# A transformer trunk on one core: six weight slots and row pairs per partition in the expert stages, and a first modulation computed by two engines

## The edit

Expert stages: two more raw slots are laid over the tile `act_hi` (16 KB per partition), so that the ring of raw slots has six there (the high and low parts still have four). A partition now takes two neighbouring rows of the weight, one run of 8 KB. The contraction rows are therefore paired differently, and the transposes of tokens and hidden rows read their columns with a stride of two elements. Opening: of the eight chunks every second one is no longer multiplied on VectorE but goes to TensorE as the moving operand, with a column of c broadcast as weights; a last matmul against ones adds VectorE's part. The sum stands on all 128 partitions, the bias is loaded broadcast, and the store and the reload of those four rows fall away.

```diff
+MOE_RING = 6
...
         AH = sb("act_hi", [P, KD, T], F32R)
+        RAW_AH = nc.alloc_sbuf_tensor_at("w_raw_more", [P, MOE_RING - RING, 2048], F32, offset=ah_at)
         AL = sb("act_lo", [P, KD, T], F32R)
...
-        ROWS0 = SC[0:1, 8448:8448 + 4 * 512]
+        BIAS0 = sc(8448, 2048)
...
         def moe_arrived(layer, n0, slot):
-            at = C_MOE0 // RING
-            return at if layer == 0 else n0 * (MOE_CHUNKS // RING) + (at + [7, 5, 4, 0][slot])
+            at = C_MOE0 // RING if slot < RING else 0
+            if layer == 0:
+                return at
+            return n0 * (MOE_CHUNKS // MOE_RING) + (at + [7, 5, 4, 0, 0, 0][slot])
...
+        def raw_slot(s):
+
+            return RAW[:, s, :] if s < RING else RAW_AH[:, s - RING, :]
...
             if n == 0:
-                hold(pool, row_out, 64)
+                return
...
             if t == 0:
-                dve.wait_ge(mod_in, 48 * (n + 1))
+                dve.wait_ge(mod_in, 48 * n + 16)
...
+        def first_ada_dve(dve, o, q):
+
+            slot = 2 * q % RING
+            dve.wait_ge(raw_arrived[slot], 16 * (2 * q // RING + 1))
+            if q >= 2:
+                dve.wait_ge(ada_ps, q - 1)
+            for k in range(4):
+                w, s = RAW[:, slot, k * 512:(k + 1) * 512], cT[:, k:k + 1]
+                if k == 0:
+                    o.step(dve.tensor_scalar(ACC1[q % 2], w, s, None, ALU.mult))
+                else:
+                    o.step(dve.scalar_tensor_tensor(ACC1[q % 2], w, s, ACC1[q % 2], ALU.mult, ALU.add))
+            dve.sem_inc(pre_dve, 1)
+            dve.sem_inc(ada_ready, 1)
+
+        def first_ada_pe(pe, q):
+
+            slot = (2 * q + 1) % RING
+            pe.wait_ge(raw_arrived[slot], 16 * ((2 * q + 1) // RING + 1))
+            for k in range(4):
+                last = nc.tensor.matmul(AUX[:, q, :], cT[:, 4 + k:5 + k].to_broadcast([P, P]), RAW[:, slot, k * 512:(k + 1) * 512],
+                                        start=(k == 0), stop=False)
+            last.then_inc(pre_pe, 1)
+            pe.wait_ge(ada_ready, q + 1)
+            nc.tensor.matmul(AUX[:, q, :], ONES[:, 0:1].to_broadcast([P, P]), ACC1[q % 2], start=False, stop=True).then_inc(ada_ps, 1)
+
+        def first_ada_row(dve, o, q):
+
+            v = norm_views(0)
+            half = v["B" if q < 2 else "S"][:, (q % 2) * 512:(q % 2 + 1) * 512]
+            dve.wait_ge(ada_ps, q + 1)
+            if q == 0:
+                dve.wait_ge(bias_in, 64)
+            o.step(dve.tensor_tensor(half, AUX[:, q, :], BIAS0[:, q * 512:(q + 1) * 512], ALU.add))
+            dve.sem_inc(row_ready, 1)
...
-        def expert_chunk(sp, layer, what, q, expert, used):
+        def expert_chunk(sp, layer, what, q, expert, slot, used):
 
             src = io[W_OF[what]][layer:layer + 1, ds(expert, 1), q * 256:(q + 1) * 256, :]
-            load_chunk(sp, q, src.rearrange("o e (k p) n -> p (o e k) n", p=P), 2, used)
+            load_chunk(sp, slot, src.rearrange("o e (p k) n -> p (o e k) n", k=2), 2, used)
...
             for i in range(8):
-                used = c0 + (i + 1)
+                used = c0 + (i + 1) if i < RING else c0 + (i - 1) if i >= MOE_RING else None
+                if i == RING:
+                    sp.wait_ge(picked, 2 * layer + 2)
                 if layer == 1 and i < RING:
                     used = c0 + 4
                     if i == 1:
                         sp.wait_ge(out_free, 3)
                     if i == 3:
                         sp.wait_ge(x_done, X_DONE[4])
-                expert_chunk(sp, layer, ["gate", "up"][i // 4], i % 4, 0, used)
+                expert_chunk(sp, layer, ["gate", "up"][i // 4], i % 4, 0, i % MOE_RING, used)
...
             C = b * MOE_CHUNKS + (c0 - 4)
             for i in range(8):
-                expert_chunk(sp, layer, ["gate", "up"][i // 4], i % 4, expert, C + (i + 1))
+                expert_chunk(sp, layer, ["gate", "up"][i // 4], i % 4, expert, (i + 2) % MOE_RING, C + (i - 1))
             for i in range(4):
-                expert_chunk(sp, layer, "down", i, before, C + (8 + i + 1))
+                expert_chunk(sp, layer, "down", i, before, (8 + i + 2) % MOE_RING, C + (8 + i - 1))
...
+        def by_pair(rows):
+
+            return rows.rearrange("q (m p k) -> q m k p", p=P, k=2)
...
-                last = nc.tensor.transpose(AUX[:, 2 + k // 4, (k % 4) * P:(k % 4 + 1) * P], XR[:, k * P:(k + 1) * P], ident)
+                last = nc.tensor.transpose(AUX[:, 2 + k // 4, (k % 4) * P:(k % 4 + 1) * P], by_pair(XR)[:, k // 2, k % 2, :], ident)
...
-                last = nc.tensor.transpose(AUX[:, 2 + k // 4, (k % 4) * P:(k % 4 + 1) * P], HID[:, k * P:(k + 1) * P], ident)
+                last = nc.tensor.transpose(AUX[:, 2 + k // 4, (k % 4) * P:(k % 4 + 1) * P], by_pair(HID)[:, k // 2, k % 2, :], ident)
...
             S = b * MOE_CHUNKS + (s0 - 4 + j)
-            return j % RING, b * 3 + (moe_arrived(layer, n0, j % RING) + j // RING), S
+            slot = (j - 4) % MOE_RING
+            return slot, b * 2 + (moe_arrived(layer, n0, slot) + (j - 4) // MOE_RING + 1), S
 
         def block_hi(act, layer, n0, s0, b, j):
             slot, arrived, S = block_at(layer, n0, s0, b, j)
-            split_hi(act, slot, slot, arrived, free_steps(S))
+            split_hi(act, slot, j % RING, arrived, free_steps(S))
...
+                if m >= RING:
+                    sp.wait_ge(pre_pe if m % 2 else pre_dve, m // 2 - 1)
+                load_chunk(sp, m % RING, k_rows(io["ada_w"][0:1, :, q * 512:(q + 1) * 512], 4, m % 2), 4, None)
...
-            for q in range(4):
-                pool.dma_start(ROWS0[:, q * 512:(q + 1) * 512], io["ada_b"][0:1, q * 512:(q + 1) * 512]).then_inc(bias_in, 16)
-            for q in range(4):
-                hold(pool, row_ready, q + 1)
-                pool.dma_start(ada_rows[q:q + 1, :], ROWS0[:, q * 512:(q + 1) * 512]).then_inc(row_out, 16)
             norm_pool(pool, 0)
+            pool.dma_start(BIAS0, io["ada_b"][0:1, 0:2048].broadcast_to([P, 2048])).then_inc(bias_in, 64)
+            hold(pool, row_ready, 4)
...
+            pe.wait_ge(cact_done, 1)
             for q in range(4):
-                ada_sum(pe, q, q % 2)
+                first_ada_pe(pe, q)
+            pe.wait_ge(row_ready, 4)
             for t in range(TT):
                 norm_pe(pe, 0, t)
...
-                ada_acc(dve, o, q, q % 2, [(2 * q) % RING, (2 * q + 1) % RING], [(2 * q) // RING + 1, (2 * q + 1) // RING + 1])
+                first_ada_dve(dve, o, q)
                 if q:
-                    ada_row(dve, q - 1)
-            ada_row(dve, 3)
+                    first_ada_row(dve, o, q - 1)
+            first_ada_row(dve, o, 3)
+            dve.sem_inc(raw_used, PRE_CHUNKS)
```

More of the change, by code:

```diff
@@ L95, in build_trunk @@
     with ctx:
+        ah_at = (nc.sbuf_base + 31) // 32 * 32
         AH = sb("act_hi", [P, KD, T], F32R)
+        RAW_AH = nc.alloc_sbuf_tensor_at("w_raw_more", [P, MOE_RING - RING, 2048], F32, offset=ah_at)
         AL = sb("act_lo", [P, KD, T], F32R)
@@ L148, in build_trunk @@
         slot_ids = [nc.dram_tensor(f"slot_ids{i}", (Y_BLOCKS * P, 1), I32, kind="Internal").ap() for i in range(2)]
-        raw_arrived = [sem(f"raw_arrived{s}") for s in range(RING)]
+        raw_arrived = [sem(f"raw_arrived{s}") for s in range(MOE_RING)]
         raw_used = sem("raw_used")
@@ L161, in build_trunk @@
         cact_done, ada_ready, ada_ps = sem("cact_done"), sem("ada_ready"), sem("ada_ps")
+        pre_dve, pre_pe = sem("pre_dve"), sem("pre_pe")
         row_ready, row_out = sem("row_ready"), sem("row_out")
@@ L251, in load_chunk @@
                 eng.sem_inc(sp_held, 1)
-            eng.dma_start(RAW[:, slot, :].rearrange("p (k n) -> p k n", k=kt), src).then_inc(raw_arrived[slot], 16)
+            eng.dma_start(raw_slot(slot).rearrange("p (k n) -> p k n", k=kt), src).then_inc(raw_arrived[slot], 16)
         def split_hi(eng, rslot, wslot, arrived, steps):
@@ L257, in split_hi @@
                 eng.wait_ge(pe_steps, steps)
-            eng.activation(WH[:, wslot, :], RAW[:, rslot, :], ACT.Copy).then_inc(hi_done, 1)
+            eng.activation(WH[:, wslot, :], raw_slot(rslot), ACT.Copy).then_inc(hi_done, 1)
         def split_lo(eng, rslot, wslot, arrived, steps, hi):
@@ L264, in split_lo @@
             eng.wait_ge(hi_done, hi)
-            eng.tensor_tensor(WL[:, wslot, :], RAW[:, rslot, :], WH[:, wslot, :].bitcast(F32),
+            eng.tensor_tensor(WL[:, wslot, :], raw_slot(rslot), WH[:, wslot, :].bitcast(F32),
                               ALU.subtract).then_inc(raw_used, 1)
@@ L378, in ada_acc @@
                     if m == 0 and k == 0:
-                        if not isinstance(q, int) or q >= 2:
-                            dve.wait_ge(ada_ps, q + (-1))
+                        dve.wait_ge(ada_ps, q + (-1))
                         o.step(dve.tensor_scalar(ACC1[buf], w, s, None, ALU.mult))
@@ L392, in ada_row @@
         def ada_row(dve, q):
```

(41 more changed lines are left out.)

## The program it belongs to

```python
c_act = jax.nn.silu(c)
sh1, sc1, g1, sh2, sc2, g2 = jnp.split(c_act @ ada_w[layer] + ada_b[layer], 6, axis=-1)
h = _modulate(_rmsnorm(x, norm_mix[layer]), sh1, sc1)      # h * (1 + scale) + shift
x = x + g1 * mixer(h)                                       # retention, then differential attention
h = _modulate(_rmsnorm(x, norm_ffn[layer]), sh2, sc2)
# experts: top-1 of 4 groups, top-2 of its 4 experts; tokens sorted into blocks of 128 per expert
def expert_block(args):
    xi, e = args                                            # xi: 128 tokens x 1024
    hid = jax.nn.silu(xi @ w1[e]) * (xi @ w3[e])            # w1, w3, w2: 1024 x 1024 each
    return hid @ w2[e]
```

## The kernel as it stood

| | |
|---|---|
| Timed, median of 3 | 2372.66 us (2372.15 to 2382.66) |
| Profiled execution, own time | 2369.24 us |
| Its span | 2367.6 us |
| TensorE busy | 2059.2 us, 87% |
| VectorE busy | 1736.0 us, 73% |
| ScalarE busy | 1274.4 us, 54% |
| Chain that ended last | PE 44%, DMA 22%, DVE 18%, issue 7%, ACT 6% |
| Of it, loads of expert weights (`w_raw<-in_moe_w`) | 20% |
| Loads of expert weights | 420, of 1024 KB, median 7.0 us from issue to landing |
| Multiply-add of the modulation (L383), 128x512 | 196, mean 752 ns |

### Profiler output for the unedited kernel

The page is one execution under the profiler, slowest core; times in us unless marked ns, Lnnn a source line. Parts: engine busy times, 40 slices in busy tenths (PEclk is TensorE's granted clock), DMA queues, the critical chain, the costliest instruction groups (busy, mean ns, idle before and its releaser), DMA issues.

```text
span 2367.6 us, 30437 instructions
## 1 busy us (share of the span) xinstructions
PE 2059.2 (87%) x9424; PEld 1644.8 (69%) x9424; DVE 1736.0 (73%) x1589; ACT 1274.4 (54%) x1200; POOL 296.6 (13%) x297
## 2 busy tenths in 40 slices
PE   1899999996799999999993987777589999999992
PEld 0768686865688878777773775555578887887882
DVE  5858686867588888888886434545668888988984
ACT  1231313233577777777773425444367777777872
POOL 2000000002211111111210000000212112101100
PEclk9999999996899999999996987787689999999996
DMA  8545565644799999999994220102389999999993
GB/s 296 179 169 182 182 205 176 206 157 144 251 363 380 364 355 382 354 355 356 353 363 177 70 82 18 63 18 73 133 296 375 369 372 360 377 371 358 377 367 135
DMA packets 201869, 601.46 MB, mean 254 GB/s; under 512 B 24347, under 2 KB 32667, under 8 KB 201824
## 3 DMA queue, kind: packets, MB, share of 16 engines
q1 hardware_dynamic: 182128, 560.00, 64.8%
q0 software_dynamic: 19696, 40.92, 5.0%
HBM read 592.03 MB, written 28.93 MB: 262 GB/s over the span
## 4 chain that ended last, share of the span: by engine, by line
PE 44%; DMA 22%; DVE 18%; issue 7%; ACT 6%; POOL 1%; DVEq 0%; SPq 0%; ACTq 0%; POOLq 0%
DMA w_raw<-in_moe_w 20%; PE acc L270 10%; PE acc L272 10%; PE acc L271 10%; DVE w_lo L265 7%; ACT w_hi L258 4%; DVE scratch L383 3%; PE aux L270 2%; PE aux L272 2%; PE aux L271 2%; PE aux L1492 2%; ACT w_raw L1390 1%; PE acc L832 1%; DVE small L1753 1%; PE aux L345 1%
## 5 line engine op out<-in xcount | busy, mean ns | idle before, releaser
L265 DVE TENSOR_TENSOR w_lo<-w_raw,w_hi 128x2048 fp32r<-128x2048 f32 x468 | 1066.0, 2289 | 254.9 <-ACT w_hi L258 241.8
L258 ACT ACTIVATE w_hi<-w_raw 128x2048 fp32r<-128x2048 f32 x468 | 895.5, 1917 | 497.5 <-DMA w_raw<-in_moe_w 269.1
L270 PE MATMUL acc<-w_hi,act_hi 128*128 128x512 f32 (+1 forms) x2016 | 780.2, 387 | 45.5 <-DVE w_lo L265 25.4
L272 PE MATMUL acc<-w_hi,act_lo 128*128 128x512 f32 (+1 forms) x2016 | 765.2, 380 | 0.0
L271 PE MATMUL acc<-w_lo,act_hi 128*128 128x512 f32 (+1 forms) x2016 | 765.2, 380 | 0.0
L270 PEld LDWEIGHTS acc<-w_hi,act_hi 128*128 128x128 f32 x2016 | 384.9, 191 | 149.0 <-DVE w_lo L265 42.3
L272 PEld LDWEIGHTS acc<-w_hi,act_lo 128*128 128x128 f32 x2016 | 384.0, 190 | 72.0
L271 PEld LDWEIGHTS acc<-w_lo,act_hi 128*128 128x128 f32 x2016 | 384.9, 191 | 65.9
L270 PE MATMUL aux<-w_hi,act_hi 128*128 128x512 f32 x560 | 224.1, 400 | 12.9 <-DVE act_lo L686 10.4
L271 PE MATMUL aux<-w_lo,act_hi 128*128 128x512 f32 x560 | 219.6, 392 | 0.0
L272 PE MATMUL aux<-w_hi,act_lo 128*128 128x512 f32 x560 | 219.4, 392 | 0.0
(11 more groups left out here) (229 smaller groups left out, 1612.3 us busy)
## 6 DMA issues: line engine op xcount, KB each, us to landing
w_raw<-in_moe_w SPq DMA_DIRECT2D x420, 1024.0 KB, 7.0
w_raw<-in_ada_w SPq DMA_DIRECT2D x48, 1024.0 KB, 5.2
w_raw<-in_ret_w_in SPq DMA_DIRECT2D x24, 1024.0 KB, 5.2
w_raw<-in_kv_ada_w SPq DMA_DIRECT2D x8, 1024.0 KB, 5.2
w_raw<-in_ret_w_out SPq DMA_DIRECT2D x8, 1024.0 KB, 5.0
x_hat<-scratch POOLq DMA_DIRECT2D x16, 512.0 KB, 6.7
w_raw<-in_kv_w SPq DMA_DIRECT2D x8, 1024.0 KB, 6.6
scratch<-y_tok SPq DMA_DIRECT2D x6, 1024.0 KB, 7.2
```

What stands on the lines that cost most here:

```text
L258: eng.activation(WH[:, wslot, :], RAW[:, rslot, :], ACT.Copy).then_inc(hi_done, 1)
L265: eng.tensor_tensor(WL[:, wslot, :], RAW[:, rslot, :], WH[:, wslot, :].bitcast(F32), ALU.subtract).then_inc(raw_used, 1)
L270: nc.tensor.matmul(out_ap, ah, wh, start=first, stop=False)
L272: return nc.tensor.matmul(out_ap, al, wh, start=False, stop=last)
```

## Measured

Faster: a run takes 1.7% less time than it did.

| | before | after |
|---|---|---|
| Timed, median | 2377.66 us (2372.15 to 2382.67, 4 runs) | 2338.83 us (2335.30 to 2339.69, 4 runs) |
| Profiled execution, own time | 2369.24 us | 2339.69 us |
| Span | 2367.6 us | 2338.1 us |
| First scaling of the norm starts | 51.16 us | 44.32 us |

The ratio is 0.9834 (0.9803 to 0.9866): the kernel became 38.8 us faster by the medians. Part of those 38.8 us is the small sample of before: timed again beside the experiments, the same kernel had medians of 2372.33 us (19 runs) and 2372.74 us (13 runs), against which the gain is about 34 us.

The account below looks back on a forecast made before the run. It took the expert stages as bounded by transfers (35.8 us per block), with TensorE just below (34.6 us). From 2372.7 us it subtracted 28 us for expert blocks and 9 us for the opening: about 2336 us, range 2314 to 2362 us.

Parts of the forecast that it names:

- The transfers are 98% busy, and so they are a limit almost level with TensorE.: Expert stages: transfers 98% busy at 361 GB/s, 35.8 us per block of twelve chunks; TensorE's floor 34.6 us.
- 35.1 us as the best that the old rate allows: Expert stages: without a higher rate, full use of the transfers would bring 98% of 35.8, or 35.1 us per block.
- Longer runs should raise the rate a little.: Expert weight loads: longer runs raise the transfer rate a little, with bytes and matmuls unchanged; no separate size given.
- Two more slots keep loads queued when the release of a slot comes late.: Expert weight ring: two more slots keep loads queued despite late releases; no separate size given.
- 0.8 us a block over 35 blocks, 28 us.: Expert stages: each block falls from 35.8 to 35.0 us, 0.8 us over 35 blocks (420 loads), 28 us gained.
- A block was put at 35.0 us after the change: Expert stages: estimated time per block after the change, 35.0 us, against 35.8 us before.
- The strided transposes cost nothing in the sum, and take twice as long in the way to a slower kernel.: Expert transposes: no cost in the forecast; the slower case adds 2.0 us per block, 70 us, ending near 2406 us.
- The opening ends near 42 us, and its gain of 9 us reaches the end in full.: Opening: norm's first scaling moves from 51.16 us to near 42 us, 46 at worst; 9 us gained in full.
- the 1.86 us assumed for each: Opening on TensorE: sixteen products and four sums at 1.86 us each take 37 us if none goes faster.

## Looking back

### Why the prediction came true, and which of its steps did not

**The main cause of the measured gain is the depth of the ring.** With four raw slots (buffers for a chunk of weights as it lands) each slot goes round a loop: the chunk lands (about 7.5 us in the chain), ScalarE makes the high part (1.93 us), VectorE the low part (2.31 us), which releases the slot, and SyncE issues the next load. In the kernel before the chain of waits, the work that each next step hung on, went through four such loops in a row, from 942.93 to 990.89 us (in one of them other work of VectorE stands in the place of ScalarE's part):

```profile
942.93 8.01 DMA w_raw<-in_moe_w
...
951.06 1.93 ACT w_hi L258
...
953.01 2.31 DVE w_lo L265
...
955.45 7.12 DMA w_raw<-in_moe_w
...
967.26 7.47 DMA w_raw<-in_moe_w
...
979.33 7.06 DMA w_raw<-in_moe_w
...
990.89 8.32 DMA w_raw<-in_moe_w
```

That is 11.99 us a round; with four outstanding a chunk comes every 3.00 us and a block of twelve every 36.0 us, against 35.83 us measured in layer 0. TensorE needs 34.45 us with contiguous transposes and 34.6 us with strided ones. With six outstanding the same round trip would allow 24.0 us on paper, a rate that no run came near; so TensorE sets the pace: 34.6 us, with a busy share of 100% from 702 to 1185 us. The landing itself hardly changed, 7.2 us in the median against 7.0 us. The decisive runs: with the new opening and six slots but the old 4 KB runs the kernel took 2334.24 us; with the opening and the 8 KB runs but four slots 2371.67 us; and the full change held to four outstanding loads took 2373.49 us (ratio 1.0011), where the full change took 2338.83 us.

The Trainium skill, page "DMA: Bandwidth & Descriptors", section "Anatomy of one DMA — SWDGE (gpsimd) path", gives a transfer that GpSimd issues a fixed part of about 2.0 us beside bytes over 436 GB/s. Carried over to one chunk of 1.049 MB, which SyncE issues here, that is an estimate of 4.4 us. The shortest landing in the kernel before was 4.7 us and the median 7.0 us. Why the median lies so far above the shortest was not tested.

Point by point:

- *The transfers are 98% busy, and so they are a limit almost level with TensorE.* This is the step that failed in mechanism. The busy share was read as the capacity. From 702 to 1185 us the kernel before moved 363 GB/s at 98% busy; the kernel with the new opening, six slots and 4 KB runs moved 381 GB/s in the same stretch. The limit was the latency of a loop of four, and the weights' own rate in it (four chunks of 1.049 MB in 11.99 us) is 350 GB/s. The step also took 35.1 us as the best that the old rate allows; six slots with 4 KB runs reached 34.47 us.
- *"Longer runs should raise the rate a little."* They lowered the busy time of the weights' queue by 17 us with four slots. In time they brought nothing that can be measured: with the strided transposes that they need, the medians are 2371.67 against 2366.71 us with four slots and 2338.83 against 2334.24 us with six. If anything, the pair of runs and strided transposes costs time.
- *Two more slots keep loads queued when the release of a slot comes late.* Right, and this alone is the gain in the expert stages.
- *0.8 us a block over 35 blocks, 28 us.* The size came close: the profiles show 20.0 us in layer 0 and 11.0 us in layer 1, together 31.0 us, less 8.3 us that the start of the two stages gave back. Two errors of size in it nearly cancel. A block was put at 35.0 us after the change, with no row that gives this figure, and took 34.6 us; and the 35.8 us before the change hold for layer 0 alone, where layer 1 took 35.3 us. The 8.3 us were in no term. At the start of a stage the fifth and sixth chunk wait for the tile under the new slots (until 584.92 us, where they had been issued by 566.7 us), and then lie over the small scatters of slot numbers, which landed 11.6 us after the last was issued instead of 5.1 us. The loss goes with the six slots: from the last scatter to the first store of layer 0 it is 73.4 and 75.5 us in the two kernels with the new opening and four slots, and 76.7 to 78.7 us in the kernels with six. How it divides between the late chunks and the slow scatters stays open: with the index load, which waits for the scatters, ahead of the two chunks the scatters landed after 5.1 us again, but the kernel took 2344.18 us and the first store came no sooner.
- *The strided transposes cost nothing in the sum, and take twice as long in the way to a slower kernel.* Neither: strided weight loads take 209 ns instead of 140 ns, but a set of eight grows from 1.03 to 1.11 us, and a block from 34.45 to 34.61 us, about 5.6 us in all. With the new opening, six slots, 4 KB runs and contiguous transposes the kernel took 2334.24 us.
- *The opening ends near 42 us, and its gain of 9 us reaches the end in full.* The first scaling started at 44.32 us instead of 51.16 us, 6.8 us earlier. The matmuls are faster than the 1.86 us assumed for each: four products took 3.60 to 6.23 us. What ends last is the load of the last chunks (rows below): VectorE waited 7.28 us for the seventh and TensorE 5.92 us for the eighth, whose issue began only at 22.18 us, behind the 2 MB of the input x. Nor does the gain pass whole: in the kernel before with the new opening alone the first scaling came 6.4 us earlier, but the last scatter of layer 0 only 3.7 us. That kernel took 2366.71 us against 2372.33 us, a ratio of 0.9984 (0.9952 to 1.0016), so in the total its gain is at the bound of what can be told.

```profile
21.63 0.51 SPq L1201 DMA_DIRECT2D x_res<-in_x  x1
...
22.18 3.70 SPq L262 DMA_DIRECT2D w_raw<-in_ada_w  x2
...
34.35 0.49 DVE L415 TENSOR_SCALAR scratch<-w_raw,small 128x512 f32<-128x512 f32 x1 [7.28 <-DMA w_raw<-in_ada_w]
...
37.03 5.46 PE L426 MATMUL aux<-w_raw,small 128*128 128x512 f32 x8 [5.92 <-DMA w_raw<-in_ada_w]
```

The forecast of 2336 us lay 3 us from the measured 2338.83 us, and part of that is luck: a limit was misread, a loss of 8.3 us was left out, and the errors of size nearly cancel. Between the two profiled executions the gain was 29.6 us (31.0 + 6.4 + 0.5 - 8.3) where 37 us were forecast. Between the medians it was 38.8 us, and about 34 us against the 32 further runs of the kernel before, whose medians were 2372.33 and 2372.74 us. Six slots against four, both with the new opening and 4 KB runs, are worth 32.5 us on the medians (2366.71 to 2334.24 us), net of what they give back at the starts.

### What to carry to other kernels

A ring of buffers has a speed of its own: the number of outstanding loads divided by the round trip from issue to release. Add up landing, every consumer that must finish, and the issue from the chain of waits, divide by the slots, and compare with the pace of the engine that ought to be the limit, before looking at the transfer rate. A DMA busy share of 98% didn't say here that the bytes were the limit. Where the issuing queue waits for releases and the consumer waits for data, suspect the loop, and test it by changing the number of outstanding loads alone. And when the added slots lie over another tile, price the start of the stage, where that tile is still in use.

### What the runs showed of the hardware beyond what was expected

- From 702 to 1185 us the busy share of the DMA engines read 0.98 at 363 GB/s and 1.00 at 381 GB/s, with the same 4 KB runs: near the top the share says little about what is left.
- Doubling the run from 4 to 8 KB saved about 1% of the queue's busy time (1512 us against 1529 us, share times span).
- A weight load of 128x128 float32 read with a stride of two elements took 209 ns against 140 ns contiguous. The Trainium skill, page "SBUF — State Buffer", section "Door 1: The DMA port swizzle", says that accesses run at full bandwidth where each 16-byte line is hit at least twice, so that strides are free up to 4 fp32 elements; here a stride of two was not free on a weight load, and the measurement decides.
- A kernel on the edge of its ring had a wide spread: ten runs with four outstanding loads went from 2358.67 to 2387.61 us, four with six slots and 4 KB runs from 2332.54 to 2339.22 us. The stores of single executions suggest why: with four loads outstanding, layer 0 begins with three to ten blocks at TensorE's pace and then goes on at the slower pace of the loop. What tips it over was not tried.
